# Two more 2 MB weight places, emptied by GpSimd's copies, in a mixture-of-experts layer

## The diff under test

Two places of 2 MB are added, `extra[0]` and `extra[1]`, in the region of intermediate tensors; `hT`, `ybT` and `silu_rep` move into that region, and some small tensors move within it. For experts 1 to 7 (the positions in the kernel's order, from 0) the loads go in another order: w_up pairs 0 and 1 into the two extra places, then the halves of w_down into the same two places, then w_up pairs 2 and 3 straight into the ring as before. GpSimd copies what has landed in an extra place to its place in the ring, eight copies of 128 x 512 for 2 MB, as soon as TensorE has used what the ring's place held. It then frees the extra place. Experts 8 to 31 are loaded as before.

```diff
+BY_WAY = 8
...
-        hT = sb("hT", KT * T)
-        area = sb("area", TT * D + 14848)
+        area = sb("area", TT * D + KT * T + 14848 + 2048)
...
+        hT = area[:, TT * D:TT * D + KT * T]
+        arena = area[:, TT * D + KT * T:]
+        ybT, silu_rep = arena[:, 10752:10752 + 4 * T], arena[:, 11776:11776 + KT * 32]
+        extra = [area[:, TT * D:TT * D + KT * CW], arena[:, 8192:8192 + KT * CW]]
...
             sp.wait_ge(order_ready, 1)
-            with sp.Fori(1, E) as e:
+            un.wait_full(sp, "logit1")
+            with sp.Fori(1, BY_WAY) as e:
+                number = expert_at(sp, e)
+                for j in range(2):
+                    sp.wait_ge(extra_read[j], 2 * e - 1)
+                    sp.dma_start(extra[j], a["w_up"][ds(number, 1), j, :, :].rearrange("e p n -> p (e n)")
+                                 ).then_inc(extra_full[j], 16)
+                for j in range(2):
+                    sp.wait_ge(extra_read[j], 2 * e)
+                    sp.dma_start(extra[j], a["w_down"][ds(number, 1), j, :, :].rearrange("e p n -> p (e n)")
+                                 ).then_inc(extra_full[j], 16)
+                sp.wait_ge(up_used, (KT - 2) * e)
+                up_load(number, 2)
+                sp.wait_ge(up_full, MAX_U * e)
+                up_load(number, 3)
+            with sp.Fori(BY_WAY, E) as e:
                 number = expert_at(sp, e)
                 for j in range(KT // 2):
...
+        @block.gpsimd
+        def _(gp):
+            def moved(j, to, landed):
+                for c in range(KT):
+                    ins = gp.tensor_copy(to[:, c * CW:(c + 1) * CW], extra[j][:, c * CW:(c + 1) * CW])
+                ins.then_inc(landed, 16)
+
+            for j in range(2):
+                gp.sem_inc(extra_read[j], 1)
+            for e in range(1, BY_WAY):
+                for j in range(2):
+                    gp.wait_ge(extra_full[j], 16 * (2 * e - 1))
+                    gp.wait_ge(up_used, (KT - 2) * (e - 1) + 2 * j + 2)
+                    moved(j, slot(NF + j), up_pair[j])
+                    gp.wait_ge(up_pair[j], 16 * e + 16)
+                    gp.sem_inc(extra_read[j], 1)
+                for j in range(2):
+                    gp.wait_ge(extra_full[j], 16 * 2 * e)
+                    if j == 0:
+                        gp.wait_ge(dn_used, (FT // 2 - 1) * (e - 1) + 2)
+                    else:
+                        gp.wait_ge(dn_full, MAX_D * e)
+                    moved(j, slot(NF + 4 + j), dn_half[j])
+                    gp.wait_ge(dn_half[j], 16 * e + 16)
+                    gp.sem_inc(extra_read[j], 1)
```

More of the change, by code:

```diff
@@ L207, in layer_kernel @@
         x_res = sb("x_res", TT * D)
-        hT = sb("hT", KT * T)
-        area = sb("area", TT * D + 14848)
+        area = sb("area", TT * D + KT * T + 14848 + 2048)
         yaT = sb("yaT", 2 * T)
-        ybT = sb("ybT", 4 * T)
         grow = sb("grow", D)
         late = sb("late", LATE_W)
-        silu_rep = sb("silu_rep", KT * 32)
         mod = sb("mod", 48)
@@ L222, in layer_kernel @@
         xn = area[:, 0:TT * D]
-        arena = area[:, TT * D:]
+        hT = area[:, TT * D:TT * D + KT * T]
+        arena = area[:, TT * D + KT * T:]
+        ybT, silu_rep = arena[:, 10752:10752 + 4 * T], arena[:, 11776:11776 + KT * 32]
+        extra = [area[:, TT * D:TT * D + KT * CW], arena[:, 8192:8192 + KT * CW]]
         cols = cst[:, C_COLS:C_COLS + R_N]
@@ L259, in layer_kernel @@
         sbT = region(8704, (8, T))
-        gates = region(10752, (16, T))
-        sbw = region(10752, (10, TRI))
+        gates = region(12288, (16, T))
+        sbw = region(12288, (10, TRI))
         prob = xn[:, 0:NG * P + NG * T]
@@ L289, in layer_kernel @@
         Y = hid
[L290 to L293, removed]
+        S = region(16384, (TT, T))
+        Sg = region(12288, (2, TT * P))
+        GT = region(12800, (2, T))
+        xw = region(13312, (8, T))
         pick = yaT[:, :].rearrange("p (c m) -> p c m", c=4)
[L295 to L303, removed]
+        lg = region(15360, (8, TT * E))
+        posm = region(15872, (TT, E + 1))
+        gate = region(15872 + 2 * (E + 1), (TT, E + 1))
+        top = region(15872 + 4 * (E + 1), (TT, 8))
+        posm2 = region(15872 + 4 * (E + 1) + 16, (TT, E + 1))
+        posm64 = rope[:, 0:TT * (E + 1)].rearrange("p (x y) -> p x y", x=TT)
+        gT = region(16128, (T,))
+        gate4 = region(13312, (TT, P))
         ada_sums = [grow[:, 0:CW], grow[:, CW:D]] + [region(i * CW, (CW,)) for i in (0, 1, 2, 3, 8, 9)]
@@ L350, in layer_kernel @@
         up_used, dn_used = sem("up_used"), sem("dn_used")
+        extra_full, extra_read = ([sem(f"{n}{j}") for j in range(2)] for n in ("extra_full", "extra_read"))
         xe_full, xe_read = sem("xe_full"), sem("xe_read")
@@ L1545, in _ @@
             logit_scale()
-            link(v.memset(arena[:, 14336:14336 + 4 * (E + 1)], 0.0))
+            link(v.memset(arena[:, 15872:15872 + 4 * (E + 1)], 0.0))
             link(v.memset(posm2, 0.0))
```

## What the kernel has to compute

```python
def expert_chunk(args):
    toks, e = args
    hu = x_pad[toks] @ w_up[e] + b_up[e]          # w_up[e]: 1024 x 2048, 8 MB
    return clamped_swiglu(hu) @ w_down[e] + b_down[e]   # w_down[e]: 1024 x 1024, 4 MB
```

## The kernel as it stood

| | before |
|---|---|
| time, median of 3 runs | 1293.12 us (1292.77 to 1293.68) |
| the profiled execution: its own time | 1292.38 us |
| its span in the profile | 1290.2 us |
| TensorE matmul busy | 1123.2 us (87%) |
| VectorE busy | 316.0 us (24%) |
| ScalarE busy | 314.2 us (24%) |
| GpSimd busy | 0.2 us |
| DMA, mean over the span | 360 GB/s, 464.89 MB |
| the chain that ended last | TensorE 58%, DMA 37%, VectorE 3% |

### Profiler output for the unedited kernel

The page is one execution under the profiler, slowest core; times in us unless marked ns, Lnnn a source line. Parts: engine busy times, 40 slices in busy tenths (PEclk is TensorE's granted clock), DMA queues, the critical chain, the costliest instruction groups (busy, mean ns, idle before and its releaser), DMA issues.

```text
span 1290.2 us, 20882 instructions
## 1 busy us (share of the span) xinstructions
PE 1123.2 (87%) x7942; PEld 569.1 (44%) x7943; DVE 316.0 (24%) x802; ACT 314.2 (24%) x589; POOL 0.2 (0%) x4
## 2 busy tenths in 40 slices
PE   6999999998998669988988989979978688687785
PEld 4745788753444233443343443433433334233332
DVE  3045463462221110312121211212111112111112
ACT  2145422032222221112122221222222122222213
POOL 0000000000000000000000000000000000000000
PEclk9999999998999889989999999999999899899898
DMA  9932664553899999469999999999999999999995
GB/s 381 428 130 98 275 279 186 216 217 151 315 419 428 428 428 370 177 240 429 426 429 428 429 428 428 429 428 430 427 430 429 429 427 428 430 427 429 429 429 249
DMA packets 33740, 464.89 MB, mean 360 GB/s; under 512 B 4002, under 2 KB 4130, under 8 KB 5540
## 3 DMA queue, kind: packets, MB, share of 16 engines
q1 hardware_dynamic: 32688, 460.98, 85.4%
q10 hardware_dynamic: 1012, 3.34, 0.7%
HBM read 463.25 MB, written 1.05 MB: 360 GB/s over the span
## 4 chain that ended last, share of the span: by engine, by line
PE 58%; DMA 37%; DVE 3%; issue 1%; SPq 0%; ACT 0%; DVEq 0%; ACTq 0%
DMA ring<-in_w_up 33%; PE psum L972 20%; PE psum L595 17%; PE psum L1049 8%; DMA ring<-in_w_down 3%; PE psum L900 3%; PE psum L964 2%; PE psum L1067 2%; DMA ring<-in_ada_quarters 1%; PE psum L661 1%; DVE area L1754 1%; PE psum L601 1%; PE psum L947 1%; DVE area L1725 0%; PE psum L891 0%
## 5 line engine op out<-in xcount | busy, mean ns | idle before, releaser
L972 PE MATMUL psum<-ring,area 128*32 128x512 f32 (+2 forms) x2432 | 391.3, 632 | 77.9 <-DMA ring<-in_w_up 77.9
L972 PEld LDWEIGHTS psum<-ring,area 128*32 128x32 f32 (+2 forms) x2432 | 107.3, 122 | 352.0 <-issue 228.7
L1049 PE MATMUL psum<-ring,area 128*32 128x256 f32 (+2 forms) x2080 | 191.3, 419 | 23.6 <-DVE area L1739 14.8
L900 PEld LDWEIGHTS psum<-area,x_res 128*128 128x128 f32 x1056 | 124.5, 196 | 33.8 <-issue 33.8
L900 PE MATMUL psum<-area,x_res 128*128 128x128 f32 x1056 | 131.2, 283 | 1.7 <-DVE area L1634 1.7
L1049 PEld LDWEIGHTS psum<-ring,area 128*32 128x32 f32 (+2 forms) x2080 | 75.9, 115 | 128.4 <-issue 66.3
L1260 ACT ACTIVATE area<-area 128x256 f32<-128x256 f32 x51 | 21.3, 417 | 420.5 <-DVE area L1714 420.5
L1714 DVE TENSOR_SCALAR area<-psum 128x256 f32<-128x256 f32 x51 | 21.7, 425 | 405.6 <-PE psum L972 405.6
L1219 ACT ACTIVATE area<-psum,mod,small 128x128 f32<-128x128 f32 (+1 forms) x272 | 101.7, 455 | 58.2 <-PE psum L900 55.1
L1248 ACT ACT_TABLE_LOAD x32 | 41.1, 1283 | 281.9 <-PE psum L947 281.9
L595 PE MATMUL psum<-ring,hT 128*128 128x512 f32 (+1 forms) x192 | 77.5, 559 | 0.0
(11 more groups left out here) (201 smaller groups left out, 632.9 us busy)
## 6 DMA issues: line engine op xcount, KB each, us to landing
ring<-in_w_up SPq DMA_DIRECT2D x128, 2048.0 KB, 22.2
ring<-in_w_down SPq DMA_DIRECT2D x64, 2048.0 KB, 22.5
ring<-in_w_in SPq DMA_DIRECT2D x10, 2048.0 KB, 16.0
ring<-in_ada_w SPq DMA_DIRECT2D x8, 2048.0 KB, 13.1
ring<-in_ada_quarters SPq DMA_DIRECT2D x4, 2048.0 KB, 18.0
ring<-in_w_out SPq DMA_DIRECT2D x2, 2048.0 KB, 10.0
ring<-in_w_in SPq DMA_DIRECT2D x4, 512.0 KB, 18.7
ring<-in_w_branch_b SPq DMA_DIRECT2D x1, 2048.0 KB, 9.3
```

The source lines that it names most:

```text
L900: ins = pe.matmul(ps[banks[i]][:, kk % 4 * P:(kk % 4 + 1) * P], x3[:, tt, kk * P:(kk + 1) * P], S[:, tt, 0:P], start=(tt == 0 and kk % 4 = ...
L972: ins = pe.matmul(ps[b][g * P // G:(g + 1) * P // G, 0:w], XT[:, kk, t0:t0 + P // G], wt[:, c0:c0 + w], start=False, stop=kk == KT - 1, sk ...
L1049: ins = pe.matmul(ps[b][g * M:(g + 1) * M, 0:w], hidT[:, p, q * P + of * M:q * P + (of + 1) * M], down_weights(kk)[:, g * W + d * CW:g * W ...
```

## Measured

The edit cost 0.96% of the run time.

| | before | after |
|---|---|---|
| time, median | 1293.4 us (1292.77 to 1294.03) | 1306.4 us (1303.34 to 1307.24) |
| the profiled execution: its own time | 1292.38 us | 1306.23 us |
| its span in the profile | 1290.2 us | 1304.1 us |
| GpSimd busy | 0.2 us | 129.0 us |

The ratio is 1.0096, with a 95% interval of 1.0079 to 1.0114: 13.0 us slower, where 12.6 us slower was forecast.

What follows compares the result with a forecast made beforehand. DMA at 429 GB/s, or TensorE where it holds back loads, was taken to bound the kernel. Lead, order and gaps summed as -6.5 + 9.8 + 9.3 = +12.6 us, giving 1305.7 us, between 1299 and 1319; slower 0.86.

Steps and rivals of the forecast that it cites:

- What bounds the kernel: Around the heavy seventh expert: DMA or TensorE limits; that expert stops DMA, then DMA runs full, so the end follows its start.
- The lead of the extra places: Before the heavy expert: weights of experts 1 and 2 load earlier, putting the stream 6.5 us ahead at about 365 us.
- The copies' gap: First half of w_down waits for GpSimd's 4.5 to 6.0 us of copies: 2.3 to 3.8 us in three experts, +9.3 summed.
- The order of the loads: Last pair of w_up now comes behind w_down, two transfers later: +9.8 us.

## Looking back

### Why the prediction was right in its sum and wrong in its terms

The main cause of the slowdown is that the stream of loads stops while GpSimd empties the two places: the next load into a place is issued only when its copies are done. With one of the eight copies left, and everything else as in the change (so that most of these weights are missing from the product), the kernel took 1291.56 us, 0.9971 of the time before (0.9955 to 0.9987); with all eight it took 1306.4 us, 1.0096 of it. Without nearly all of the copying the change gains 0.3%; with it, it loses 1%.

**What bounds the kernel (right).** The prediction said that DMA limits the experts ahead of the heavy seventh one, that this expert stops DMA, and that the end then moves with its start. (The heavy expert's products with w_up take 35.7 us, where those of the first expert take 21.8.) In the traces the rest of the span, from the first load of expert 8, takes 722.9 us before and 722.6 us after. All of the difference lies ahead of that load.

**The lead of the extra places (mis-sized: 6.5 us forecast, about 3.6 us measured).** The prediction expected the extra places to put the stream 6.5 us ahead at about 365 us, since loads for expert 1 begin before TensorE has used the first expert's weights. All times here are counted from the first expert's first product with w_up (308.36 us before, 309.44 us after). The last pair of w_up ahead of the heavy expert landed 156.5 us after it before and 174.5 us after it now. With two transfers for the order taken off, the stream is 8.2 us later (174.5 - 156.5 - 9.8). With 11.8 us lost from 370 to 480 us, 3.6 us of lead had been there, by difference. The rates bear that out: 290 GB/s instead of 273 from 300 to 370 us are 2.8 us of the stream, and 1.1 us for the later start make it 3.9 us. Up to about 359 us the lead was 6.6 us, counted in the same way (284 GB/s over 59.44 us after, 241 over 58.36 us before). With one copy of eight, the last pair landed 8.5 us earlier by the same count (157.8 - 156.5 - 9.8), nearly the 9.8 us of two transfers. So the copies cost lead in the first two experts already, where the prediction charged nothing for them.

**The copies' gap (right in kind, too small: 9.3 us forecast, 11.8 us measured).** The prediction let the first half of w_down wait until GpSimd has emptied the place of the first w_up pair. The eight copies took 4.5 to 5.1 us, within the estimate of 4.5 to 6.0 us from ScalarE's and VectorE's passes. (The 566 ns that it took for ScalarE are the mean of a group of several shapes; those of 128x512 alone take 599 ns.) But an expert lost 4.1 to 4.8 us instead of 2.3 to 3.8: the first pairs landed at 387.7, 421.85, 455.3 and 488.8 us, 33.5 to 34.2 us apart, where 29.3 would do. (That is 13.1 us in three experts; the 11.8 us are from the rate between 370 and 480 us.) The prediction counted the gap from landing to landing, and by that count it is 2.9 us: 12.7 us for two transfers instead of 9.8. But the stream stops earlier than that. The second pair landed at 426.8 us, and from 424.5 us on DMA already moved only 36 GB/s; the first half was issued at 426.81 us, and from 420 to 430 us 257 GB/s instead of 428 are 4.0 us lost. The rest shows in the landings one transfer later, as the second half landed 6.1 us behind the first instead of 4.9. That copying slows the transfers themselves isn't the cause; between 440 and 450 us DMA moved 428 GB/s while GpSimd was busy for 4.5 us:

```profile
440.00:450.00 10.00, 3.64 (x16) 0.60 (x16) 0.00 (x0) 0.00 (x0) 4.51 (x8) 0.53 1.00 428
```

The Trainium skill's page "GPSIMD Engine Reference", section "4.1 Engine selection", says that operations with one input run at roughly line rate on GpSimd. The trace has 624 ns for a copy of 128x512, beside 599 ns for ScalarE's passes of that size and 451 to 692 ns for VectorE's copies of it, and so bears that out in rough terms.

**The order of the loads (+9.8 us forecast; what could be had back is less).** The prediction charged two transfers, because the last pair of w_up now comes behind w_down. In the order of the stream that stands. But putting w_up first again, with all copies, brought the heavy expert's start forward by 8.2 us in the profiled execution, which was the fastest of four, and the time only from a ratio of 1.0096 to 1.0064, about 4 us. With one copy of eight it brought the start forward by 3.8 us. TensorE then waits for the end of w_down instead. So the price of the order lies between about 4 and 8 us, and the runs don't settle it closer.

**A term that the prediction did not have (-5.4 us).** Behind the heavy expert TensorE had no instructions for 3.59 us before, and for 1.02 us after; and its next products ran slower before, with a granted clock of 0.66 from 560 to 570 us behind that idle time (in part the lower of the two levels, 1.2 GHz), against 1.00 from 578 to 588 us after (2.4 GHz). Before, loads of expert 7 are under way at that moment; with the change they are done. With expert 7 loaded as before, and experts 1 to 6 by way of the places, the wait was 3.76 us again and the kernel took 1311.3 us (ratio 1.0135 against 1.0096). The Trainium skill's page "Runtime: NRT & Kernel Launch", section "Instruction fetch mechanics", says that a taken branch out of the instructions at hand makes a DMA fetch of the target necessary before execution goes on. The wait here stands at such a branch, from the code of the heavy expert's class into that of another class, and the DMA packets of the traces agree. In all eight traces two packets of 16 KB of an instruction queue come there, 3.0 to 3.3 us apart, and TensorE goes on 0.3 to 0.6 us after the second has begun. Where expert 7 was loaded early (the change and four of its variants), the first begins 2.4 to 2.6 us ahead of the wait (574.55 us after, with the wait from 577.14). Where its loads are under way (before, with the places unused, and with six experts by way of them), it begins 0.0 to 0.2 us behind the start of the wait (557.61 us before, with the wait from 557.59). So the fetch does not take longer beside the weights; it begins later. What holds it back is not shown.

**The sum.** Forecast: -6.5 + 9.8 + 9.3 = +12.6 us. Measured from the first expert's first product: -3.6 + 9.8 + 11.8 us for lead, order (as counted) and gaps, and 0.5 us more from the last landing to the heavy expert's start (27.06 instead of 26.53 us), make the 18.5 us at that start; less 5.4 us behind it, +13.1 us at the first load of expert 8. Two terms were too kind to the change, by about 5 us together, and one that was not seen gave 5 us back. That the two cancel is luck: the number was right by that, and not because each step was.

**What was ruled out.** The new layout is not the cause: with the places unused the kernel took 1294.18 us (ratio 0.9984, 0.9965 to 1.0002). And the loss is no single payment: with experts 1 to 19 by way of the places it took 1350.0 us (ratio 1.043), 3.6 us more for each of the twelve added.

### What to carry to other kernels

A place through which transfers are passed on by a copy must have enough other transfers in flight to cover the copy and the landing of the next load: here 4.7 + 7.7 us stood against 9.8 us of two transfers. Count a gap by the rate too, and not only by landings: here the landings of one pair and one half showed 2.9 us, and the whole expert lost 4.1 us or more. Where DMA was the limit, the two places paid once, by 8.5 us when seven eighths of the copying were left out; the gap in refilling them was paid in each expert, 3.6 us for each of the twelve added. Order loads by when they are used, and look for what becomes the last one once the order is changed.

### What the runs showed that was not expected

At the branch behind the heavy expert TensorE had no instructions for 1.0 to 1.3 us in the five kernels that load expert 7 early, and for 3.6 to 3.8 us in the three in which its weights are on their way (before, with the places unused, and with six experts by way of them). The loads alone don't make a branch slow, nor does an idle DMA make it fast. In the kernel before, the branch into the heavy expert cost 1.1 us and the others 0.4 to 0.9 us with DMA at 420 to 430 GB/s, in waits in which no packet of an instruction queue begins. Ahead of the first expert the chain has 2.44 us of waiting for nothing that the profile shows (300.00 to 302.44 us), with DMA at 3 GB/s from 300 to 310 us, and packets of the instruction queues come in that time.

Of the 5.4 us between before and after, 2.6 us are that wait; the rest came from slower products behind it. The first ten products took 2.55 us instead of 1.42, and the 64 products with w_up took 8.55 us instead of 6.87.
